# Feed-forward weights: one block sum per projection made by two loads begun by GpSimd

**Profiler page.** One profiled execution on the slowest core, in us unless ns is written; L12 is line 12 of the kernel. 1 busy time (PEld: TensorE's weight loads), 2 busy tenths in 40 slices (PEclk: granted clock), 3 DMA queues, 4 the chain that ended last, 5 costly groups with the idle time before them and its releaser, 6 DMA issues. The chain is left out here.

```text
span 3571.0 us, 68802 instructions
## 1 busy us (share of the span) xinstructions
PE 3248.5 (91%) x28367; PEld 2974.8 (83%) x28367; DVE 1956.7 (55%) x2486; ACT 1210.0 (34%) x1824; POOL 511.6 (14%) x637
## 2 busy tenths in 40 slices
PE   6999998569978999868888969999999999999997
PEld 6999998348866777644447969999999999999997
DVE  4222221753336666336643257777777777777776
ACT  4111111533324665224412143333333333333333
POOL 2000000353433333453100000000000000000000
PEclk8999999669988999769999989999999999999999
DMA  7343341565545443364252222333333332333332
GB/s 218 111 116 114 105 109 47 192 186 141 129 124 204 188 192 149 130 174 99 59 183 78 88 53 83 107 95 107 95 101 107 95 107 89 107 101 95 107 95 96
DMA packets 494715, 426.27 MB, mean 119 GB/s; under 512 B 126101, under 2 KB 444022, under 8 KB 489822
## 3 DMA queue, kind: packets, MB, share of 16 engines
q1 hardware_dynamic: 474638, 304.72, 29.5%
q0 software_dynamic: 19312, 117.78, 9.3%
q10 hardware_dynamic: 512, 0.00, 0.0%
HBM read 382.96 MB, written 66.78 MB: 126 GB/s over the span
## 5 line engine op out<-in xcount | busy, mean ns | idle before, releaser
L2756 PE MATMUL d_ps<-f_t_hi,f_w_hi 128*128 128x260 f32 x2464 | 699.4, 284 | 40.8 <-DVE f_t_lo_r L3026 33.1
L2757 PE MATMUL d_ps<-f_t_lo_r,f_w_hi 128*128 128x260 f32 x2464 | 698.3, 283 | 0.0
L2756 PEld LDWEIGHTS d_ps<-f_t_hi,f_w_hi 128*128 128x128 f32 x2464 | 466.4, 189 | 41.5 <-issue 33.7
L2757 PEld LDWEIGHTS d_ps<-f_t_lo_r,f_w_hi 128*128 128x128 f32 x2464 | 466.7, 189 | 0.0
L2775 PE MATMUL d_ps<-f_hid_r,f_w_hi 128*128 128x260 f32 x2816 | 457.3, 283 | 0.0
L2818 ACT CAST f_w_hi<-f_raw 128x1024 fp32r<-128x1024 f32 x242 | 254.0, 1049 | 499.5 <-PE d_ps L2775 268.9
L2758 PE MATMUL d_ps<-f_t_hi,f_raw_r 128*128 128x260 f32 x1408 | 398.9, 283 | 0.0
L2775 PEld LDWEIGHTS d_ps<-f_hid_r,f_w_hi 128*128 128x128 f32 x2816 | 388.6, 189 | 0.0
L2898 DVE TENSOR_TENSOR f_raw_r<-f_raw,f_w_hi 128x1024 fp32r<-128x1024 f32 x242 | 295.7, 1222 | 50.1 <-ACT f_w_hi L2818 50.1
L53 PE MATMUL p_ps<-xh,p_w_hi 128*128 128x264 f32 (+2 forms) x1504 | 306.5, 285 | 10.6 <-DVE p_w_lo L306 10.6
L55 PE MATMUL p_ps<-xl,p_w_hi 128*128 128x264 f32 (+2 forms) x1504 | 306.0, 285 | 0.0
(11 more groups left out here) (479 smaller groups left out, 5861.6 us busy)
## 6 DMA issues: line engine op xcount, KB each, us to landing
p_w<-in_w_in SPq DMA_DIRECT2D x46, 1024.0 KB, 5.6
f_raw<-in_w_gate SPq DMA_DIRECT2D x88, 512.0 KB, 3.9
f_raw<-in_w_up SPq DMA_DIRECT2D x88, 512.0 KB, 3.9
f_raw<-in_w_down SPq DMA_DIRECT2D x66, 512.0 KB, 3.6
wo_raw<-in_w_o SPq DMA_DIRECT2D x16, 1024.0 KB, 5.5
f_sums<-in_w_down SPq DMA_DIRECT2D x22, 512.0 KB, 3.6
rk_chunks<-r_outb POOLq DMA_DIRECT2D x8, 1280.0 KB, 6.2
s_cur<-rk_chunks SPq DMA_DIRECT2D x8, 1280.0 KB, 7.3
```

Source lines behind the costliest of these rows:

```text
L2756: pe.matmul(out, w, xh, start=(m < 4 and k == 0), stop=False, skip_group_check=True)
L2757: pe.matmul(out, w, xl, start=False, stop=False, skip_group_check=True)
```

**Old kernel.**

- median of three runs: 3572.64 us (3566.69 to 3572.89)
- span of the profiled execution: 3571.0 us
- TensorE busy (matmul): 3248.5 us, 91%
- VectorE busy: 1956.7 us, 55%
- ScalarE busy: 1210.0 us, 34%
- GpSimd busy: 511.6 us, 14%
- DMA, whole span: 426.27 MB, mean 119 GB/s
- DMA, 2300 to 3540 us (parts of the feed-forward stage): 121.44 MB, mean 98 GB/s

**Reference program.**

```python
def channel_mix(x, lw):
    h = rms_norm(x, lw['g_ffn'])
    return x + (jax.nn.silu(h @ lw['w_gate']) * (h @ lw['w_up'])) @ lw['w_down']
```

**Change tried.** S1 of gate and of up is no longer added on VectorE. GpSimd begins a plain load of A21 from HBM into the sums buffer, waits until it has landed, and begins a second load, of A22, that adds onto what lies there (`accum_op`). For up the pair is begun once the gate's S1 product, the last reader of the buffer, is done (`used` at 4 in a part); for gate, once the up S1 product of the part before is done (`used` at 11). A21 and A22 themselves are still loaded by SyncE. VectorE's S2 and ScalarE's `high` of S1 now wait for `s1_loaded`; the order of VectorE's other instructions is as before.

```diff
+        s1_loaded = sem("s1_loaded")
@@ GpSimd
+                def half_sum(i, q, used_at=None):
+                    n = q * PC + S1
+                    at = i * (2 * P) + P if isinstance(i, int) else pool.snap(i * (2 * P) + P, min_val=0, max_val=D_FF - P)
+                    if used_at is not None:
+                        pool.wait_ge(used, used_at)
+                        take_wait(g, pool)
+                    for p in range(2):
+                        src = (gate_v, up_v)[q][:, p * KH:(p + 1) * KH, bass.ds(at, P)]
+                        if p:
+                            pool.wait_ge(s1_loaded, i * 64 + q * 32 + 16)
+                            take_wait(g, pool)
+                            pool.dma_start(weights_f(n), src, accum_op=ALU.add).then_inc(s1_loaded, 16)
+                        else:
+                            pool.dma_start(weights_f(n), src).then_inc(s1_loaded, 16)
+
+                half_sum(0, 0)
+                half_sum(0, 1, S1 + 1)
+                with pool.Fori(1, PARTS) as i:
+                    half_sum(i, 0, i * W - W + PC + S1 + 1)
+                    half_sum(i, 1, i * W + S1 + 1)
@@ ScalarE, high
-                        act.wait_ge(added, (i * 2 + q) * 4 + {S1: 1, S2: 2, S3: 3, S4: 4}[m])
+                        if m == S1:
+                            act.wait_ge(s1_loaded, i * 64 + q * 32 + 32)
+                        else:
+                            act.wait_ge(added, (i * 2 + q) * 3 + {S2: 1, S3: 2, S4: 3}[m])
@@ VectorE, add
-                        S1: (a21, a22, ALU.add, None),
-                        S2: (weights_f(q * PC + S1), a11, ALU.subtract, count + 1),
+                        S2: (weights_f(q * PC + S1), a11, ALU.subtract, None),
...
+                    if m == S2:
+                        dve.wait_ge(s1_loaded, i * 64 + q * 32 + 32)
@@ VectorE, part
                             if q == 0 and m == 5:
-                                for t in (S1, S2, S3):
+                                for t in (S2, S3):
                                     add(i, 1, t)
...
                             if not last:
-                                add(i + 1, 0, S1)
                                 add(i + 1, 0, S2)
```

More of the change, by code:

```diff
@@ L2900, in add @@
                 def add(i, q, m):
-                    count = (i * 2 + q) * 4
-                    a11, a12, a21, a22 = (weights_f(q * PC + n) for n in (A11, A12, S3, A22))
+                    count = (i * 2 + q) * 3
+                    a11, a12, a21 = (weights_f(q * PC + n) for n in (A11, A12, S3))
                     x, y, op, needs = {
-                        S1: (a21, a22, ALU.add, None),
-                        S2: (weights_f(q * PC + S1), a11, ALU.subtract, count + 1),
+                        S2: (weights_f(q * PC + S1), a11, ALU.subtract, None),
                         S3: (a11, a21, ALU.subtract, None),
-                        S4: (a12, weights_f(q * PC + S2), ALU.subtract, count + 2)}[m]
-                    for n in {S1: (S3, A22), S2: (A11,), S4: (A12,)}.get(m, ()):
+                        S4: (a12, weights_f(q * PC + S2), ALU.subtract, count + 1)}[m]
+                    if m == S2:
+                        dve.wait_ge(s1_loaded, i * 64 + q * 32 + 32)
+                    for n in {S2: (A11,), S3: (S3,), S4: (A12,)}[m]:
                         wait_loaded(dve, i, q * PC + n)
@@ L3013, in _ @@
                 last.then_inc(var_ready, 1)
-                add(0, 0, S1)
                 dve.wait_ge(root_ready, 1)
```

**Forecast.** TensorE was taken to bound the feed-forward stage; 22 gaps of 6 us (132 us) behind up's late sum, plus some 15 us of lower clock, on top of about 3572 us led to 3715 us predicted, range 3640 to 3815.

**After the run.** New time over old: 1.0608, so slower.

The changed kernel takes 3790.62 us (median of 4 runs, 3784.73 to 3795.9) against 3572.76 us before (median of 4): a ratio of 1.0608, interval 1.0587 to 1.0628. The forecast was slower, 3715 us, within 3640 to 3815.

The account below looks back on a forecast made before the run.

Parts of the forecast that it names:

- TensorE bounds the stage: Feed-forward stage: no idle time before TensorE's matmuls; VectorE's S1 sums, 54 us in all, lie off that path.
- Gate's pair has room: Gate's S1: the loads may begin about 2939.0 and VectorE reaches the sum at 2960.5, some 21 us later.
- Up's pair has about 5 us: Up's S1: loads begin about 2918.9, S2 must start by 2923.9, so both would have to land within 5 us.
- The pair takes 11 us: Up's loads: 4.5 us plain, 6.5 us adding; low part of A11 at 2933.5, TensorE stands 6 us per part, 132 us.
- A lower clock: TensorE behind each gap in the feed-forward parts: a lower granted clock could add some 15 us.
- The rivals: Feed-forward stage: other causes than late sums, namely traffic, GpSimd's queue or the adding operation, set against lateness before the follow-up runs; no chance given.
- Extra traffic: Every pair of loads costs time: about 3682 us with one pair kept, about 3790 us with up's own buffer; no chance given.
- The addition in the load: Up's second load: the adding operation itself is the loss, so a plain one gives about 3573 us; no chance given.
- both loads land within 2.5 us each: Up's pair, strongest other side: no wait, time near 3572 us; chance of staying within 0.2% 0.03.

**Why the prediction was right, and what it sized too small.**

**The main cause is that up's sum comes too late, by a chain of two loads that cannot begin before gate's S1 product has freed the buffer.** In the traced part the sum was there 12.6 us after that product, while VectorE had about 5 us before its next instructions were late for TensorE; TensorE then stood 7.6 us and ran for another 5 us at a granted clock of 0.50. With the pair kept for up alone the kernel took 3793 us, with the pair kept for gate alone 3583 us, and with both pairs kept but up's begun a part earlier into a buffer of its own 3592 us; the kernel before took 3578 us beside all three.

- *TensorE bounds the stage and has no idle time; taking the sum off VectorE gains nothing by itself.* Right. The prediction showed it on two groups of matmuls that always follow others. Ahead of the first matmul of each block TensorE was idle 40.8 us, but all of that lies at the start of the stage, and from 2300 to 3500 us TensorE was busy throughout. VectorE was busy 47.6 us less after the change. With up's pair begun a part earlier, and so all of that work still off VectorE, the time from gate's S1 product to up's was 20.13 us, as in the kernel before.
- *Gate's pair has room.* Right for 21 of the 22 parts: from up's S1 product to the next gate's it is 43.27 us before and after. Missed: in the first part gate's pair can begin only with the stage, and VectorE waits 4.03 us for it, about 4 us of the total.
- *Up's pair has about 5 us, and what comes later stops TensorE one for one.* Right. With one load instead of two VectorE went on 5.3 us after gate's S1 product on average, and the time from that product to up's grew by 0.5 us; with two it went on after 12.5 us, and TensorE stood 7.5 us.
- *The pair takes 11 us, so TensorE stands 6 us in each part, 132 us in all.* Right in kind, too small: this term was estimated from SyncE's load of 3.9 us as 4.5 us plain and 6.5 us adding. Measured from the end of the S1 product in the traced part, the second load was begun at 5.6 us and the sum was there 7.1 us later, at 12.6 us. The page's 171.2 us of waiting include 6.7 us at the start of the stage; the gaps behind up's pair are the other 164.5 us, 7.5 us in each part.
- *A lower clock could add some 15 us.* Too small by a factor of more than three, and no row stood behind the 15. From gate's S1 product to up's the 22 parts grew by 214.3 us; 164.5 us of these are gaps, and the other 50 us, 2.3 us in each part, go to the slow matmuls behind them, in the traced part 24 of them at 0.22 us apart instead of 0.12. Every long gap had to be paid twice, in waiting and in clock.

So the sum is 164 + 50 + 4 = 218 us, where the forecast had 132 + 15. Those two terms on top of the 3573 us before make 3720 us; the forecast said 3715. The measured 3791 us lies in the range, in its upper part, because each of the two estimated terms was too small.

The Trainium skill, page "DMA: Bandwidth & Descriptors", section "Anatomy of one DMA — SWDGE (gpsimd) path", fits a DMA begun by GpSimd as about 2.0 us plus its bytes over 436,000 per us; that makes an estimate of 3.2 us for 512 KB and 6.4 us for the pair, and a gap of about 1.4 us. The trace disagrees, and it decides: a plain load of up took 4.5 us from issue to landing (median, in the kernel whose second load does not add), and the pair was there 12.6 us after the S1 product. The addition is a small part of that; whether the other loads in flight are the rest was not tested.

The Trainium skill, page "DMA: Bandwidth & Descriptors", section "Rules for kernel authors", says that an accumulating DMA beside another access of the same bytes has to wait for the semaphore of the earlier DMA. That is the wait between the two loads; leaving it out was not tried.

The rivals fell. Extra traffic alone costs 10.7 us in all, seen only when all the loads were gathered in the down chunks, where the time from up's S1 product to the next gate's became 43.77 instead of 43.27 us. The addition in the load costs 1.44 us in each part: with a plain second load, the sum left out, the kernel took 3763 us beside 3578 us for the kernel before. That both loads land within 2.5 us each, so that no wait arises, was far off: a plain one alone took 4.5 us.

**What to carry to other kernels.**

Moving work off an engine that isn't the bottleneck is judged by the latency of what replaces it: find the event that lets the new chain begin (here the last reader of a shared buffer), the instant at which an in-order engine first needs the result, and compare the chain's full length, every load behind the other, with the time between them. The same two loads in the same kernel cost nothing where they had 21 us, and nearly 10 us in each part where they had 5. An in-order engine that waits holds up everything behind the wait, here the low part of A11, which did not need the sum; it cannot simply go first, since it is written over the block that the sums still read.

**What the runs showed of the hardware.**

- An adding load moves in many more packets than a plain one. The queue of GpSimd's transfers had 19,312 packets before, 45,360 with 22 pairs of loads and 71,408 with 44, so a pair takes (45,360 - 19,312) / 22 = 1,184; with 22 of the adding loads made plain it had 51,696, so an adding load of 512 KB takes 896 packets more than a plain one: 1,040 against 144. Yet the addition made only 1.4 us of each part's 9.7.
- GpSimd's instruction that begins the adding load takes 1.56 us, against 0.90 us for the plain one ahead of it. The addition is not the only thing that makes it longer: begun directly behind an adding load, into the buffer of its own, up's plain load took 1.55 us, too.
- A TensorE gap of 6.3 or 7.6 us was followed by some 5 us at a granted clock of 0.50; gaps of 0.8 us at most left the clock at 1.00.
- The clock's price did not shrink with the gap. With the plain second load the gaps were 125.5 us in all instead of 164.5 us, but from gate's S1 product to up's the parts still grew by 625.5 - 442.8 = 182.7 us: 57 us beyond the gaps, where the changed kernel had 50. So a sum that was there 1.8 us earlier saved only 1.44 us.
